# Seven products instead of eight for the gated-linear and gate products of a two-stream transformer block

**Profile.** The page is one execution under the profiler, slowest core; times in us unless marked ns, Lnnn a source line. Parts: engine busy times, 40 slices in busy tenths (PEclk is TensorE's granted clock), DMA queues, the critical chain, the costliest instruction groups (busy, mean ns, idle before and its releaser), DMA issues.

```text
span 4054.7 us, 35226 instructions
## 1 busy us (share of the span) xinstructions
PE 3910.1 (96%) x12954; PEld 2187.0 (54%) x12954; DVE 2244.9 (55%) x4063; ACT 867.0 (21%) x1737; POOL 399.4 (10%) x254
## 2 busy tenths in 40 slices
PE   7999999999999999999999999999999999899999
PEld 3444555555554555554445444446666457657665
DVE  5893521999204455557215169705666456746666
ACT  2103510000213111113115100113111334432111
POOL 1110000434131000000000024220000001000000
PEclk9999999999999999999999999999999999999999
DMA  7652001111121111111120122122222212002222
GB/s 268 216 197 67 6 21 60 45 45 59 42 78 58 42 62 63 62 62 45 62 83 6 42 83 81 65 99 78 83 88 96 63 53 86 9 21 83 83 90 77
DMA packets 125752, 297.02 MB, mean 73 GB/s; under 512 B 5346, under 2 KB 13586, under 8 KB 125600
## 3 DMA queue, kind: packets, MB, share of 16 engines
q1 hardware_dynamic: 107920, 236.58, 16.7%
q0 software_dynamic: 17680, 58.35, 4.4%
HBM read 292.74 MB, written 2.18 MB: 73 GB/s over the span
## 4 chain that ended last, share of the span: by engine, by line
PE 87%; DVE 8%; ACT 2%; DMA 1%; issue 1%; DVEq 0%; SPq 0%; ACTq 0%
PE psum L381 32%; PE psum L2211 30%; PE psum L2263 12%; PE psum L2205 3%; PE psum L1061 2%; PE psum L2308 2%; PE psum L2291 1%; ACT sb_rc L1963 1%; DVE sb_kvt L2574 1%; DVE sb_rc L2574 1%; DMA sb_ra<-in_ada_w 1%; PE psum L1167 1%; ACT sb_rb L1963 1%; DMA sb_ring<-in_ada_w 1%; PE psum L1187 0%
## 5 line engine op out<-in xcount | busy, mean ns | idle before, releaser
L2211 PE MATMUL psum<-sb_ht,sb_ring 128*128 128x512 f32 (+1 forms) x2448 | 892.1, 525 | 0.0
L2211 PEld LDWEIGHTS psum<-sb_ht,sb_ring 128*128 128x128 f32 x2448 | 463.9, 190 | 421.7 <-issue 399.6
L2660 DVE SCALAR_TENSOR_TENSOR sb_rc<-sb_rc,sb_vec x960 | 475.8, 572 | 0.1
L381 PE MATMUL psum<-sb_ring,sb_rc 128*128 128x512 f32 x868 | 393.4, 595 | 7.5 <-DVE sb_rc L527 7.5
L1963 ACT ACTIVATE sb_rc<-psum 128x512 f32<-128x512 f32 (+2 forms) x311 | 155.2, 521 | 1048.2 <-DVE sb_ra L543 309.4
L2263 PE MATMUL psum<-sb_ring,sb_ht 128*128 128x512 f32 x832 | 365.7, 598 | 3.5 <-ACT sb_ht L1963 2.8
L1963 ACT ACTIVATE sb_kvt<-psum 128x512 f32<-128x512 f32 (+4 forms) x214 | 108.2, 532 | 935.6 <-PE psum L2211 760.5
L381 PE MATMUL psum<-sb_ht,sb_ring 128*128 128x256 f32 (+1 forms) x1152 | 305.4, 415 | 0.0
L381 PEld LDWEIGHTS psum<-sb_ring,sb_rc 128*128 128x128 f32 x868 | 164.8, 190 | 217.1 <-issue 204.8
L2211 PE MATMUL psum<-sb_rc,sb_ring 128*128 128x512 f32 (+1 forms) x768 | 276.6, 522 | 4.4 <-ACT sb_rc L1963 2.5
L2263 PEld LDWEIGHTS psum<-sb_ring,sb_ht 128*128 128x128 f32 x832 | 157.4, 191 | 206.3 <-issue 202.9
(11 more groups left out here) (377 smaller groups left out, 4602.0 us busy)
## 6 DMA issues: line engine op xcount, KB each, us to landing
sb_ring<-in_w_in SPq DMA_DIRECT2D x37, 2048.0 KB, 7.9
sb_ring<-in_w_ff SPq DMA_DIRECT2D x32, 2048.0 KB, 8.2
sb_ring<-in_w_ffn SPq DMA_DIRECT2D x16, 2048.0 KB, 7.8
sb_rc<-in_ada_w POOLq DMA_DIRECT2D x26, 1024.0 KB, 5.7
sb_ra<-in_ada_w POOLq DMA_DIRECT2D x14, 1024.0 KB, 5.9
sb_ring<-in_w_gmlp_o SPq DMA_DIRECT2D x4, 2048.0 KB, 7.8
sb_ring<-in_w_attn_o SPq DMA_DIRECT2D x4, 2048.0 KB, 7.7
sb_ring<-in_w_conv_o SPq DMA_DIRECT2D x4, 2048.0 KB, 7.8
```

The costliest lines, as they stand in the source:

```text
L381: last = pe.matmul(bank(to, width), left[k], right[k], start=k == 0, stop=k == depth - 1)
L2211: last = pe.matmul(bank(b + v, m), ring[:, slot, k, j * P:(j + 1) * P], rhs[:, k, a:a + m], start=k == 0, stop=k == KT - 1)
L2660: step = stt(conv_slot(j, a, m), conv_slot(j + 1, a + k, m), vec[:, j, k:k + 1], conv_slot(j, a, m), op0=ALU.mult, op1=ALU.add)
```

**Timings so far.**

- time, median of 3 runs: 4054.37 us (4054.32 to 4061.87)
- profiled execution, its span: 4054.7 us
- matrix engine (PE) busy: 3910.1 us, 96%
- vector engine (DVE) busy: 2244.9 us, 55%
- scalar engine (ACT) busy: 867.0 us, 21%
- GpSimd (POOL) busy: 399.4 us, 10%
- share of PE in the chain that ended last: 87%

**Reference program.**

```python
p = h @ w_in[l]                                   # 1024 x 8704
gu = gelu(p[..., GU_OFF:GV_OFF])
gv = rms_norm(gelu(p[..., GV_OFF:CG_OFF]), gmlp_norm_g)
g_out = chunk_spatial_gate(gu, gv, gmlp_ws, gmlp_bs) @ w_gmlp_o
a = p[..., CG_OFF:GATE_OFF]                       # 2 x 1024 columns
gl = a[..., :CONV_WIDTH] * sigmoid(a[..., CONV_WIDTH:])   # gated linear
y = depthwise_conv(gl, conv_w) + conv_b           # 31 taps along the tokens
c_out = silu(layer_norm(y, norm_g, norm_b)) @ w_conv_o
gates = sigmoid(p[..., GATE_OFF:])                # 3 x 1024 columns
y = (ga * (attn @ w_attn_o) + gg * g_out + gc * c_out) @ w_out
x = x + g1 * rms_norm(y, mix_post_g)              # then a feed-forward of width 4096
```

**Change tried.** The 5120 columns of gated-linear and gate products are computed in 20 units of 256 channels per layer. A unit splits weights and tokens into 2 x 2 quadrants and computes seven products of four steps, on half the tokens (384 or 256 columns), in three PSUM banks. The vector engine forms four sums of weights per unit and three sums of results; the scalar engine copies partial results aside four times and copies or gates the last quadrant. The sums of tokens are formed during attention. A unit's closing product is issued behind the third product of the next unit. The convolution's taps are full width, two tiles in turn, and dealt out between the units. Branch outputs stand between pairs of gate units. In layer 0, `x` holds scratch and is loaded again afterwards.

```diff
+            def mixing(l):                       # matrix engine
...
+                def close(u):
+                    pe.wait_ge(*s_mix_cp.at(l, 4 * u + 4))
+                    multiply(mix_set(u)[1], mix_weights(slot_of[u], u)[3], t4, False, s_mix_end)
+
+                def unit(u, slot, chained):
...
+                    multiply(b, a11, b11, True, s_mix_ps)
+                    pe.wait_ge(*s_mix_s.at(l, u + 1))
+                    multiply(c, s1, t1, True, s_mix_ps)
...
+                    multiply(a, a12, b21, True, s_mix_ps)
+                    if chained:
+                        close(u - 1)
+                    pe.wait_ge(*s_mix_cp.at(l, 4 * u + 1))
+                    multiply(b, s2, t2, False, s_mix_ps)
+                    pe.wait_ge(*s_mix_cp.at(l, 4 * u + 2))
+                    multiply(c, s4, b22, False, s_mix_ps)
+                    pe.wait_ge(*s_mix_cp.at(l, 4 * u + 3))
+                    multiply(b, a21, b12, False, s_mix_ps)
...
+                for u in range(10):
+                    if u % 2 == 0:
+                        slot = take()
+                    unit(u, slot, u > 0)
+                for c in range(4):
+                    if c:
+                        slot = take()
+                        unit(8 + 2 * c, slot, False)
+                        unit(9 + 2 * c, slot, True)
+                    outs(c // 2, c % 2, (u_cm, q_cm)[c // 2], 9 + 2 * c)
+                slot = take()
+                unit(16, slot, False)
...
+                over_channels(lambda v, a, m: conv_slot(l, KT, v * (TOK + 2 * PAD), m), s_mean_ps)
+                unit(17, slot, True)
+                slot = take()
+                unit(18, slot, True)
...
+                over_channels(lambda v, a, m: u_cm[:, 0, a:a + m], s_var_ps)
+                unit(19, slot, True)
+                close(19)
+                pe.wait_ge(*s_conv_cm.at(l, KT))
+                outs(2, 0, u_cm, None)
+                outs(2, 1, u_cm, None)
...
+            def weight_sums(l, u):               # vector engine
+                slot, loaded = mix_loaded(l, u)
+                dve.wait_ge(*loaded)
+                if u >= 2:
+                    dve.wait_ge(*s_mix_ps.at(l, 6 * u - 7))
+                a11, a12, a21, a22 = mix_weights(slot, u)
+                s_ = mix_sums(u)
+                ch.link(tt(s_[:, 0, :, :], a21, a22, ALU.add))
+                ch.note(tt(a21, a11, a21, ALU.subtract))
+                ch.link(tt(s_[:, 1, :, :], s_[:, 0, :, :], a11, ALU.subtract))
+                tt(s_[:, 2, :, :], a12, s_[:, 1, :, :], ALU.subtract).then_inc(s_mix_s.sem, 1)
...
+                for u in range(16):
+                    first_sum(l, u)
+                    if u - 1 in PRODUCTS:
+                        gated_linear(l, u - 1)
+                    if u >= 4:
+                        convolve(f1)             # taps: 5 in layer 0, 4 in layer 1
+                    second_sum(l, u)
+                    if u >= 4:
+                        convolve(f2)             # 3 and 3
+                    third_sum(l, u)
+                    if u < 8:
+                        weight_sums(l, u + 2)
+                    if u >= 4 and (u < 9 or u % 2 == 0):
+                        convolve(f3)             # 6 and 5
+                    if u >= 9 and u % 2:
+                        convolve(f4)             # 22 and 24
+                        weight_sums(l, u + 1)
+                        convolve(f3)
+                        weight_sums(l, u + 2)
+                        convolve(f3)
...
+                fetch(cgb(1), s_mix_end.at(l, 2))    # ring blocks
+                fetch(cga(1), s_mix_end.at(l, 4))
...
-                channel_major(s_cgb_ps, l, s_cgb_sb, 2, 4, ht, l, [s_att_pt.at(l, UN[l]), s_att_sb.at(l, OH[l])])
-                channel_major(s_cga_ps, l, s_glu_ready, 2, 0, ht, l, [s_sv_ready.at(l, KT)])
-                ...
-                product(4 + 2 * (j % 2), slot, j % 4, ht, streams(l)).then_inc(s_bg_ps.sem, 1)
```

More of the change, by code:

```diff
@@ L135, in build_program @@
         bs_row = rc[:, 2 * RD + 512:2 * RD + 1024].rearrange("p (g q) -> p g q", g=4)
-        gate = kv[:, 0:4, :].rearrange("p a b -> p (a b)")
-        gate4 = kv[:, :, :].rearrange("p a b -> p (a b)").rearrange("p (j n) -> p j n", j=4)
         branch = kt[:, :, :]
-        last_gates = ra[:, 0:4 * NALL].rearrange("p (j n) -> p j n", j=4)
-        def gate_of(b, j):
-            return last_gates[:, j % 4, :] if b == 2 and j >= 4 else gate4[:, j % 4, :]
+        gates = (acc, u_cm, q_cm)
         SN, SG, SY, SQ = 0, 6, 12, 24
-        def conv_slot(j, start, n):
-            return rc[:, bass.ds(RD + j * GW + start, n)]
+        SLOT = (GW, 680)
@@ new lines, in conv_slot @@
+        def conv_slot(l, j, start, n):
+            if l == 0 and j == KT + 1:
+                return rope_state[:, start:start + n]
+            return rc[:, RD + j * SLOT[l] + start:RD + j * SLOT[l] + start + n]
+        MIX = 20
+        MIX_BLOCK = (0, 1, 2, 3, 4, 6, 8, 10, 12, 13)
+        MIX_SET = (1, 0, 1, 0, 1, 0, 1, 0, 1, 0, 0, 1, 1, 0, 0, 1, 1, 0, 1, 0)
+        SIGMOIDS, PRODUCTS = (0, 1, 4, 5), (2, 3, 6, 7)
+        mix_first = {}
+        xflat = x[:, :, :].rearrange("p a b -> p (a b)")
@@ new lines, in half_of, with mix_set, mix_before, mix_channels @@
+        def half_of(l):
+            return (AT if l == 0 else MT) * P // 2
+        def mix_set(u):
+            return [3 * MIX_SET[u] + i for i in range(3)]
+        def mix_before(u):
+            return max((v for v in range(u) if MIX_SET[v] == MIX_SET[u]), default=None)
+        def mix_channels(u):
+            return u % 2 + 2 * (u // 4 if u < 8 else u // 2 % 2)
+        def mix_pair(u):
+            buf = acc if u < 12 else gates[(u - 8) // 4]
+            return buf[:, 2 * (u % 4):2 * (u % 4) + 2, :]
@@ new lines, in mix_quadrants, with mix_sums, mix_turned @@
+        def mix_quadrants(l, u):
+            h, pair = half_of(l), mix_pair(u)
+            return pair[:, 0, 0:h], pair[:, 0, h:2 * h], pair[:, 1, 0:h], pair[:, 1, h:2 * h]
+        def mix_sums(u):
+            return kvt[:, 1536 * (u % 2):1536 * (u % 2) + 1536].rearrange("p (m k n) -> p m k n", m=3, k=4)
+        def mix_turned(l, m):
+            if l == 0:
+                return xflat[:, 1536 * m:1536 * m + 1536].rearrange("p (k n) -> p k n", k=4)
+            if m == 2:
+                return x[:, MT, :].rearrange("p (k n) -> p k n", k=4)
+            return ht[:, 4 * m:4 * m + 4, TOK:NALL]
@@ L1787, in _ @@
                 cgb, cga = cols(w, CG_OFF + DM), cols(w, CG_OFF)
+                out_w = [cols(t[wo][l], 0) for wo in ("w_gmlp_o", "w_attn_o", "w_conv_o")]
+                gate_w = [cols(w, GATE_OFF + gi * DM) for gi in (1, 0, 2)]
                 fetch(q(0), free[0])
@@ L1794, in _ @@
                 fetch(gv(1), s_gu_ps.at(l, 8))
+                mix_first[l] = loaded[0]
                 fetch(cgb(0), s_gv_ps.at(l, n))
[L1796 to L1808, removed]
+                fetch(cga(0), s_gv_ps.at(l, 2 * n))
+                fetch(cgb(1), s_mix_end.at(l, 2))
+                fetch(cga(1), s_mix_end.at(l, 4))
+                fetch(gate_w[0](0), s_mix_end.at(l, 6))
+                fetch(out_w[0](0), s_mix_end.at(l, 8))
+                fetch(gate_w[0](1), s_mix_end.at(l, 10))
+                fetch(out_w[0](1), s_bo_ps.at(3 * l, 4))
+                fetch(gate_w[1](0), s_mix_end.at(l, 12))
+                fetch(out_w[1](0), s_bo_ps.at(3 * l, 8))
+                fetch(gate_w[1](1), s_mix_end.at(l, 14))
+                fetch(out_w[1](1), s_bo_ps.at(3 * l + 1, 4))
+                fetch(gate_w[2](0), s_mix_end.at(l, 16))
+                fetch(gate_w[2](1), s_bo_ps.at(3 * l + 1, 8))
+                fetch(out_w[2](0), s_mix_end.at(l, 18))
+                fetch(out_w[2](1), s_mix_end.at(l, 20))
+                if l == 0:
+                    sp.wait_ge(*s_mix_sb.at(0, 3 * MIX))
+                    sp.dma_start(x[:, 0:MT, :], t["x"][0].rearrange("(t p) d -> p t d", p=P)).then_inc(s_x_back.sem, 16)
+                    sp.dma_start(x[:, MT:AT, :], t["ctx"][0].rearrange("(t p) d -> p t d", p=P)).then_inc(s_x_back.sem, 16)
                 for c in range(2):
@@ L1926, in _ @@
                             pool.tensor_tensor(acc[:, j, 0:n * P], acc[:, j, 0:n * P], o, ALU.add).then_inc(s_merged.sem, 1)
+                if l == 0:
+                    pool.wait_ge(*s_conv_ready.at(0, KT))
+                    load(rope[:, :, :], t["rope"].rearrange("(t p) d -> p t d", p=P), s_rope_back)
                 pool.wait_ge(*s_bo_ps.at(3 * l + 2, KT))
@@ L2052, in conv_root, with conv_silu @@
                 for v, (a, m) in enumerate(streams(l)):
-                    last = fn(kt[:, 1, a:a + m], bank(2 + v, m), ACT.Sqrt, scale=1.0 / DM, bias=eps[:, 0:1])
+                    last = fn(kt[:, 1, a:a + m], bank(6 + v, m), ACT.Sqrt, scale=1.0 / DM, bias=eps[:, 0:1])
                 last.then_inc(s_std_sb.sem, 1)
-            def conv_silu(l):
-                for j in range(KT):
```

(251 more changed lines are left out.)

216 lines of the change are left out of this document (113 added, 103 removed).

**After the run.** The edit saved 1.0% of the run time.

The changed kernel takes 4017.05 us (median of 4 runs, 4016.39 to 4017.94) against 4054.35 us (median of 4): a ratio of 0.9898, interval 0.9883 to 0.9912, faster by 1.0%. The forecast was 3944 us.

A forecast was written before the change was run, and what follows sets the result against it. The matrix engine was taken to bound the two stretches where the change acts. From 4054.35 us, savings of 135 us in layer 0 and 15 us in layer 1, against 40 us of waits, gave 3944 us, range 3900 to 3995.

The forecast's parts named there:

- The sign: Whole kernel: faster by over 0.2% with chance 0.93, within 0.2% 0.02, slower 0.05.
- 135 us off layer 0's gated-linear and gate products: Layer 0: direct products at 517 us replaced by seven products at 382 us, 135 us less.
- 15 off layer 1's: Layer 1: 640 matmuls of 512 columns at 275.8 us become 1120 of 256 at 261 us, 15 us less.
- 40 for waits: Matrix engine: 40 us for all added waits, including units 4 to 8, GpSimd's merge and the normalisation's end.
- the price of a pair of matmuls: Layer 0: a 512 and 256 pair costs 808 ns, two matmuls of 384 cost 672 ns; most of the gain.
- The forecast's own window: Inside layer 0's branch products: matrix engine busy all of 200 us, vector engine 195 us with the convolution.
- The seven products' 382 us: Layer 0: 1120 matmuls of 384 columns at 0.341 us each, 382 us.
- the forecast's 150 us: Both layers' gated-linear and gate products: 150 us less on the path, before waits.
- The 0.233 us for 256 columns: Layer 1: price per 256-column matmul, taken as 12.8/55, giving 261 us for 1120.
- units 4 to 8: Layer 0: vector engine needs 19 to 21 us a unit against 19 us of matrix work, so some waiting.
- The closing product's place: Behind three products of the next unit: leaves about 8 us for copies, enough by the forecast's numbers.
- The strongest case against: Late weight load or merge blocks vector and scalar engines in most of 40 units: 200 us waits, about 4105 us; slower 0.05.

**Why the prediction was wrong.**

**The sign was right, the size was not: 37 us came of 110.** The forecast took 135 us off layer 0's gated-linear and gate products, 15 off layer 1's, and 40 for waits.

**The step that failed is the price of a pair of matmuls, one of 512 and one of 256 columns, put at 808 ns.** It came from adding the busy times of the two shapes' groups, 326.8 + 190.4 = 517 us for 640 pairs. Each record is drawn longer (592 and 379 ns) than the time to the next start (428 and 216 ns); as the shapes alternate, each overlap stands in both groups. The forecast's own window gave the true price: 622 records in 200 us that are fully busy, 0.643 us a pair, 412 us in all. The direct products' groups of layer 0's stretch sum to 326.8 + 190.4 + 130.9 + 76.1 + 65.4 + 38.1 = 828 us in 671 us, which should have stopped the sum. The chip settles it: with the gate products and branch outputs of layer 0 cut into two equal pieces of 384 columns, the kernel before took 4056.47 us against 4058.08 us, where 808 against 672 ns would have saved 104 us. There was no gain in the shape.

The seven products' 382 us has the same fault in small: the measured groups sum to the same figure, but at 18.06 us a unit the engine spends 361 us. So the direct price was some 105 us too high and the other 21, and of the forecast's 135 us about 52 were there to be had.

The Trainium skill says the same of the mechanism: "TensorE: Matmul & The Clock Gate", section "Step-by-step: what each phase is for", lets one matmul's drain overlap the next one's start. The trace agrees: a record of 384 columns lasts 486 ns and the next starts after 322.5 ns. The Trainium skill, "Trainium Kernel Development and Optimization", section "Performance Expectations", also calls matmul busy time a bad measure of how close a kernel is to its limit, because matmuls are pipelined. The trace agrees in kind: 828 us of summed busy time stand in 671 us.

**The main cause of the measured gain is one product in eight, at a nearly unchanged price per column.** In layer 0 the two channel tiles of a unit took 32 pairs, 20.64 us (41.28 us for 64 pairs); seven products take 18.06 us, so 2.58 us are saved 20 times, 51.6 us. In layer 1 a record of 512 columns costs 0.428 us (374 records in 160 fully busy us) and a product of eight 256-column records 1.73 us: 13.69 against 12.09 us a unit, 32 us. Together 84 us could be had, in place of the forecast's 150, and 37 arrived. With three of the closing product's four steps left out, the kernel took 3968.61 us: 48.4 us less where 65 us of columns went, so a product is worth most of its columns here, but not all.

**Layer 1's 15 us was too small by the same fault the other way.** The 0.233 us for 256 columns came from a short group of 55 records whose drawn ends count; the spacing is 0.216 us, so the 1120 records cost 242 us and not 261.

**The 40 us for waits came out near in sum, by luck, and wrong in place.** Of the 84 us, 57 arrived in the two stretches, so 27 were lost inside. Another 12 went in front of them, in attention and its tail: there the matrix engine waits 10.9 us longer for the vector engine than before; the sums of tokens and the first weight sums stand there now, which no run took apart. The rest, some 5 us, lies behind. The forecast looked for waits in units 4 to 8, in GpSimd's merges and at the end of the normalisation. From 600 to 1000 us, which holds units 4 to 8 and all branch outputs of the first two branches, the changed kernel shows none: full-width taps follow each other at 0.96 us, not 1.1, and 14 of them with 4.3 us of sums make 17.8 us, about the unit's 18.06 us. Behind the merges (4.8 us) and the normalisation (1.9 us) the engine waits no longer in layer 0 than before (4.8 and 2.7 us). The waits stood at the mean over the channels, where the normalisation begins, 10.9 and 8.6 us, since the vector engine summed the convolved tiles behind unit 16's sums although its taps had ended 56 us before the first wait began. With that sum moved directly behind the taps the kernel took 3990.95 us, 26.1 us less; the two stretches became 13.4 and 8.7 us shorter, which is 22 of the 27 us lost inside.

**The closing product's place was judged rightly in kind.** The forecast said that three products of the next unit, 8 us, are enough for the copies. With the closing product at the end of its own unit the kernel took 4041.77 us, 24.7 us more; each unit then took 0.91 us longer in layer 0 and 0.80 us in layer 1, waiting for the copy. This placement brings two thirds of the change's 37 us.

**The strongest case against, the vector and scalar engines blocked by a late load or merge at 5 us a unit, did not come.** In the units' own products the matrix engine waited for copies 1.4 us in all in layer 0 and 1.5 us in layer 1.

**What to carry to other kernels.**

Price a matmul by its spacing, records in a fully busy window or the starts in the timeline, and never by adding the busy times of groups that alternate; a sum of groups longer than the stretch is the warning. Saving one product in eight is worth an eighth of the columns: 512, 384 and 256 columns cost 0.84 ns a column here, within 1%, so no gain lies in the cut of the pieces. Check first how much of that eighth the added waits can take. When the engine that everything waits for has been idle shortly before, suspect the order: here moving one sum ahead shortened the two stretches by 22 us.

**What the runs showed of the hardware that was not expected.**

A pause of the matrix engine costs more than its length. Windows of the kernel after, ahead of the 10.94 us wait, directly behind it and later:

```profile
1000.00:1014.00 14.00, 13.87 (x44) 7.82 (x42) 1.11 (x2) 1.51 (x4) 2.99 (x2) 1.00 0.39 145
1024.80:1032.00 7.20, 7.19 (x17) 4.18 (x18) 3.92 (x8) 0.49 (x1) 0.00 (x0) 0.74 0.01 2
1032.00:1040.00 8.00, 8.00 (x27) 4.69 (x26) 0.00 (x0) 1.94 (x4) 0.00 (x0) 1.00 0.00 1
```

The granted clock fell to a mean of 0.74 behind it, a mix of 2.4 and 1.2 GHz; the four records of the mean took 2.72 us from start to next start, in place of 1.29 with the sum moved ahead, and the next product 3.08 in place of 2.58. From the start of the product ahead of the wait to the start of the second product behind it 19.48 us pass (1011.13 to 1030.61), and 6.45 us with the sum moved ahead (1010.74 to 1017.19). So the wait cost 13.0 us, of which 10.94 are drawn as idle, and 13.4 us went from the stretch with it gone.

GpSimd's products of the first branch's outputs and gates, 768 elements wide, took a mean of 10.8 us before and 3.8 us after by their drawn spans, though the vector engine was busy with taps around both. Taps and operands changed together, so the cause is open. The group before:

```profile
L1923 POOL TENSOR_TENSOR sb_rb<-sb_kvt 128x768 f32<-128x768 f32 x8 | 86.6, 10834 | 258.3 <-ACT sb_kvt L1963 258.3
```

The group after:

```profile
L2004 POOL TENSOR_TENSOR sb_rb<-sb_kvt,sb_rb 128x768 f32<-128x768 f32 x8 | 30.6, 3827 | 265.9 <-ACT sb_kvt L2047 265.9
```

The unchanged program behind layer 1's stretch took 1297.9 us before, 1304.1 after the change and 1298.2 with the early sum. In the middle of it the granted clock was 0.97, 0.95 and 0.97; why it differed is not settled.
